# State-space heads taken two at a time on TensorE, with one mask buffer and one decay buffer more and the odd heads' differences formed on ScalarE

## The chip, the cores and the metric

One of the eight cores of a Trainium2 chip runs the whole program. The metric is the device time in microseconds (us) of one execution; lower is better. In the profile the engines are PE (TensorE), DVE (VectorE), ACT (ScalarE), POOL (GpSimd) and SP (SyncE, which here only issues DMAs); PEld is TensorE's weight load.

## The reference, cut to what matters

The program is one inference step of a two-layer decoder. The change touches the Mamba-2 state-space heads of layer 1, for a prompt of 1024 positions in 8 chunks of 128, with 16 heads of width 64, a state of 128, and 2 groups of B and C:

```python
acs = jnp.cumsum(ac, axis=2)
causal = jnp.tril(jnp.ones((lc, lc), bool))[None, None, :, :, None, None]
seg = jnp.exp(jnp.where(causal, acs[:, :, :, None] - acs[:, :, None, :], -jnp.inf))
cb = jnp.einsum('bctgn,bcsgn->bctsg', cc, bc)
y_diag = jnp.einsum('bctsg,bctsgr,bcsgrp->bctgrp', cb, seg, xc)
...
y_off = jnp.einsum('bclgn,bcgrpn,bclgr->bclgrp', cc, h_prev, jnp.exp(acs))
y = (y_diag + y_off).reshape(b, nc * lc, nh, hp)[:, :l]
```

For each head, `y_diag` needs a mask matrix for each chunk (the exponential of differences of the running sum `acs`, times `cb`), and `y_off` needs C scaled by exp(`acs`), against the state that entered the chunk. The skip term `d_skip * xs` is added afterwards.

## The kernel before

Everything is written by hand for five engines, each with its own list of instructions in program order; they meet at semaphores. Long streams of projections (line L319) surround a stage of its own for the heads, between the functions `pe_states` and `pe_gmlp`. At that time the positions' values `xdt`, the entering states `hprev`, the products C·B `cbT` (the causal triangle already applied) and the running sums `acs_n` lie in SBUF. For each head h:

- **SP** (`sp_heads`) loads the row of running sums, broadcast to all partitions, into `work[:, h % 2]`. It waits until head h-2 has been read from there.
- **ACT** (`act_heads`): `e(h)` writes exp(row) to `ce_buf[h % 2]` (L2242); it needs the row, and head h-2 to have left that buffer, that is TensorE to have finished head h-2 (`head_products`). `seg(h)` takes the exponential of the differences in place (L2246). The order in the program is `seg(h + 1)`, `e(h + 2)`.
- **POOL** (`pool_heads`) multiplies `ce_buf` by C (L2259), in one instruction of 1024 columns.
- **DVE** (`dve_heads`): `diff(h)` forms min(row - own sum, 0) with eight instructions of 128 columns (L2273) in `m_buf[h % 3]`, then the masks are multiplied by `cbT` (L2289), and after each second head `y(c)` adds the skip term to the products in PSUM (L2280). The order is `diff(h + 1)`, mask h, and `y` of the pair before after each odd head.
- **PE** (`pe_heads`): 15 products of a 128x64 stationary operand with 128 columns for each head (L2307 for the masks, L2309 for the scaled C), each of which the profile shows as two records. The even head writes PSUM partitions 0 to 63, the odd one 64 to 127: two column groups of the array. It starts a head when both `ce_ready` and `m_ready` have come for it.

In the trace names, `acc` and one slice of `hprev` are the three `m_buf`; `xbc` 8 and 9 are the two `ce_buf`; `work` holds the rows and `cbT`. When all 16 heads are done SP issues the loads of the next stage (`gv`, `sp_gmlp`), and TensorE waits for them.

One other place matters for the prediction. In the attention of layer 0, `pe_values` (L1047) also makes products of a 128x64 stationary operand with 128 columns, and it alternates between PSUM partitions 0 to 63 and 64 to 127 from one product to the next:

```python
for j in range(i + 1):
    for r in range(2):
        v0 = P * j + FD * r
        mm = pe.matmul(out_ps[head_rows(r)], proj[:, 8 + hp, v0:v0 + FD],
                       pT[:, r, j], start=(j == 0), stop=(j == i))
```

And in `act_sample_state` (L2466) ScalarE runs eight activations in a row of 128 columns each, with a scale read from a column.

Of the kernel before, what the change touches and what calls it, by code (L numbers as in the profile page):

```python
# [21 lines left out]
F32 = mybir.dt.float32  # L22
F32R = mybir.dt.float32r
I32 = mybir.dt.int32
ALU = mybir.AluOpType
ACT = mybir.ActivationFunctionType
# [5 lines left out]
P = 128  # L32
D = 1024
DC = D // P
SEQ = 1024
NT = SEQ // P
# [8 lines left out]
FH, FD = 8, 64  # L45
# [6 lines left out]
SH, SD, SN, SG = 16, 64, 128, 2  # L52
# [9 lines left out]
def hybrid_step(nc, A, O):  # L62

    with ExitStack() as ctx:
        sems = {}

        def sem(name):
            if name not in sems:
                sems[name] = ctx.enter_context(nc.semaphore(name))
            return sems[name]  # L70

        def sb(name, shape, dt=F32, at=None):
            return (at or ctx).enter_context(nc.sbuf_tensor(name, shape, dt))
# [12 lines left out]
        band = sb("band", [P, 4, P])  # L86
        suf = sb("suf", [P, DECB * NPG * FH])
        raw_w = sb("raw_w", [P, 2, DC, P])
        spl_w = sb("spl_w", [P, 2, 2, DC, P], F32R)
        ident = sb("ident", [P, P])  # L90
        ones = sb("ones", [P, P])
# [101 lines left out]
        xbc = sb("xbc", [P, 12, TOK], F32, rest)  # L193
        acc = sb("acc", [P, 2, TOK], F32, rest)
        work = sb("work", [P, 4, 1024], F32, rest)
        tail = sb("tail", [P, 12, CONVW - 1 + DECB], F32, rest)
        convT = sb("convT", [P, 12, DECB, CONVW - 1], F32, rest)
        acs_n = sb("acs_n", [P, NT, SH], F32, rest)
# [12 lines left out]
        cbT = work[:, 2:4].rearrange("p g (i n) -> p g i n", n=P)  # L211

        xs_area = ExitStack()
        xdt = sb("xdt", [P, NT, SI], F32, xs_area)
        hprev = sb("hprev", [P, NT, SI], F32, xs_area)
# [15 lines left out]
        ps = ctx.enter_context(nc.psum_tensor("ps", [P, 8, 512], F32))  # L231
# [25 lines left out]
        def step(name):  # L257
            return next(names.index(name) + 1 for names in STEPS.values() if name in names)
# [111 lines left out]
        def chain(eng, name):  # L370

            s, n = sem(name + "_chain"), chains.setdefault(name, [0])

            def then(ins):
                n[0] += 1
                ins.then_inc(s, 1)
                eng.wait_ge(s, n[0])
            return then
# [1839 lines left out]

        m_buf = [acc[:, 0, 0:SEQ], acc[:, 1, 0:SEQ], hprev[:, NT - 1]]
        ce_buf = [xbc[:, 8, 0:SEQ], xbc[:, 9, 0:SEQ]]

        def tiled(ap):
            return ap.rearrange("p (i n) -> p i n", n=P)

        def sp_heads(sp):
            sp.wait_ge(sem("state_products"), NT)
            for h in range(SH):
                if h == 1:  # L2230
                    sp.wait_ge(sem("last_stored"), 16)
                if h >= 2:
                    sp.wait_ge(sem("head_exp"), h - 1)
                    sp.wait_ge(sem("head_diff"), h - 1)
                sp.dma_start(work[:, h % 2], acs_d[h:h + 1, :].to_broadcast([P, SEQ])).then_inc(sem(f"row_loaded{h % 2}"), 16)

        def act_heads(act):
            def e(h):
                act.wait_ge(sem(f"row_loaded{h % 2}"), 16 * (FH // 2 + h // 2 + 1))
                if h >= 2:  # L2240
                    act.wait_ge(sem("head_products"), h - 1)
                act.activation(ce_buf[h % 2], work[:, h % 2], ACT.Exp).then_inc(sem("head_exp"), 1)  # L2242

            def seg(h):
                act.wait_ge(sem("head_diff"), h + 1)
                act.activation(m_buf[h % 3], m_buf[h % 3], ACT.Exp).then_inc(sem("head_seg"), 1)  # L2246
            e(0)
            e(1)
            seg(0)
            for h in range(SH):  # L2250
                if h + 1 < SH:
                    seg(h + 1)
                if h + 2 < SH:
                    e(h + 2)

        def pool_heads(pool):
            for h in range(SH):
                pool.wait_ge(sem("head_exp"), h + 1)
                pool.tensor_tensor(ce_buf[h % 2], ce_buf[h % 2], xbc[:, 10 + h // (SH // SG), 0:SEQ],  # L2259
                                   ALU.mult).then_inc(sem("ce_ready"), 1)  # L2260

        def dve_heads(dve):
            dve.wait_ge(sem("state_products"), NT)

            def diff(h):
                dve.wait_ge(sem(f"row_loaded{h % 2}"), 16 * (FH // 2 + h // 2 + 1))
                if h == 2:
                    dve.wait_ge(pe_steps, step("lastT_ready"))
                if h >= 3:
                    dve.wait_ge(sem("head_products"), h - 2)  # L2270
                for i in range(NT):
                    b = slice(P * i, P * (i + 1))
                    ins = dve.tensor_scalar(m_buf[h % 3][:, b], work[:, h % 2, b], acs_n[:, i, h:h + 1], 0.0,  # L2273
                                            ALU.subtract, ALU.min)
                ins.then_inc(sem("head_diff"), 1)

            def y(c):
                dve.wait_ge(sem("head_products"), 2 * c + 2)
                b = 2 * (c % 4)
                dve.scalar_tensor_tensor(out=xbc[:, c, 0:SEQ], in0=xbc[:, c, 0:SEQ], scalar=dskip[:, c:c + 1],  # L2280
                                         in1=ps[:, b:b + 2, :].rearrange("p a n -> p (a n)"),
                                         op0=ALU.mult, op1=ALU.add).then_inc(sem("y_ready"), 1)
            diff(0)
            for h in range(SH):
                g = h // (SH // SG)
                if h + 1 < SH:
                    diff(h + 1)
                dve.wait_ge(sem("head_seg"), h + 1)
                dve.tensor_tensor(tiled(m_buf[h % 3]), tiled(m_buf[h % 3]), cbT[:, g], ALU.mult).then_inc(sem("m_ready"), 1)  # L2289
                if h % 2 and h > 1:  # L2290
                    y(h // 2 - 1)
            y(SH // 2 - 1)

        def pe_heads(pe):
            for h in range(SH):
                c = h // 2
                rs = slice(SD * (h % 2), SD * (h % 2 + 1))
                if h == 4:
                    pe.wait_ge(act_steps, step("last_ready"))
                if h % 2 == 0 and c >= 4:  # L2300
                    pe.wait_ge(sem("y_ready"), c - 3)
                pe.wait_ge(sem("ce_ready"), h + 1)
                pe.wait_ge(sem("m_ready"), h + 1)
                for i in range(NT):
                    out = ps[rs, 2 * (c % 4) + i // 4, P * (i % 4):P * (i % 4 + 1)]
                    cs = slice(SD * h, SD * (h + 1))
                    mm = pe.matmul(out, xdt[:, i, cs], m_buf[h % 3][:, P * i:P * (i + 1)], start=True, stop=(i == 0))  # L2307
                    if i:
                        mm = pe.matmul(out, hprev[:, i - 1, cs], ce_buf[h % 2][:, P * i:P * (i + 1)], start=False, stop=True)  # L2309
                mm.then_inc(sem("head_products"), 1)  # L2310


        w_sp = xbc[:, 9, 0:GW].rearrange("p (g n) -> p g n", g=4)
# [256 lines left out]
        def _(sp):  # L2570
# [4 lines left out]
            for L in range(DEPTH):  # L2575
                if L == 0:
                    sp_memory(sp, 0)
                    sp_stream(sp, "ab_out", wo, skip=1)
                else:
                    load_pair(sp, G0["cd_z"], *cd_src("cd_z")(0))  # L2580
                    sp_cd_in(sp)
                    load_pair(sp, G0["cd_out_d"], *w_out_d(0), nk=4)
                    sp_cd_prep(sp)
                    sp_heads(sp)
                    sp_gmlp(sp)
                    sp_memory(sp, 1)
                    sp_stream(sp, "cd_out_y", w_out_y, skip=1)
                sp_mem_weights(sp, L)
                wq = square(A["w_xq"][L])
                load_pair(sp, G0[f"xq{L}"], *wq(0))  # L2590
                sp_memory_out(sp, L)
                sp_stream(sp, f"xq{L}", wq, skip=1)
                wo = square(A["w_xo"][L])
                load_pair(sp, G0[f"xo{L}"], *wo(0))
                sp_cross(sp, L)
                sp_stream(sp, f"xo{L}", wo, skip=1)
                sp_ff(sp, L)
# [155 lines left out]
```

## Time and profile before

| | |
|---|---|
| median of 3 runs | 3855.66 us (3851.53 to 3861.66) |
| the profiled execution: own time | 3853.86 us |
| the profiled execution: span | 3852.1 us |
| PE busy | 3407.9 us (88%) |
| DVE busy | 1465.0 us (38%) |
| ACT busy | 1002.0 us (26%) |
| POOL busy | 398.6 us (10%) |
| granted TensorE clock, mean | 0.945 of full speed |

The profiled execution's own time is its span and 1.8 us around it. The shares are averages over many stages with different limits; what the heads' stage waits for is read from its own stretch, 2281 to 2375 us from the start. The granted clock has two levels there, 1.2 GHz (shown as 0.50) and 2.4 GHz (1.00).

### The profile page before, as it was taken

The page shows a single profiled execution, that of the slowest core. Times are in us where ns is not written, and L with a number is a line of the kernel's source. Part 1 is how long each engine was busy: PE and PEld are TensorE (multiplying, and loading weights), DVE is VectorE, ACT ScalarE, POOL GpSimd, SP SyncE. Part 2 cuts the span into 40 slices and gives each one's busy share as a digit, 9 for nine tenths or more (in the row PEclk, how much of TensorE's full clock was granted, in tenths as well). Part 3 has the DMA queues.
Part 4 walks back from the last instruction along what each step waited for, and adds up shares of the span by engine and source line. Part 5 has one row for each costly group of instructions (what it writes and reads, how often), then busy time and mean ns, then how long its engine had stood idle before and what let it go on. Part 6 is the DMA issues. An engine that isn't in the chain of part 4 may idle for free.

```text
span 3852.1 us, 54394 instructions
## 1 busy us (share of the span) xinstructions
PE 3407.9 (88%) x21246; PEld 3188.3 (83%) x21246; DVE 1465.0 (38%) x2169; ACT 1002.0 (26%) x1311; POOL 398.6 (10%) x283
## 2 busy tenths in 40 slices
PE   7985789799989999999699966797999799999996
PEld 6973458796889999999689955696978799999996
DVE  1555444524342222223403457856144522122226
ACT  2123442423131011011313323435132311111112
POOL 1664102000200000001000033010001000000001
PEclk9987999999989999999899989899999899999997
DMA  4673641324111111111121114322261111111111
GB/s 133 205 239 120 229 146 46 115 97 165 45 31 46 44 48 45 44 44 38 47 77 60 55 52 148 126 66 85 68 225 38 33 44 44 49 44 44 44 38 56
DMA packets 366737, 319.80 MB, mean 83 GB/s; under 512 B 19681, under 2 KB 308882, under 8 KB 366212
## 3 DMA queue, kind: packets, MB, share of 16 engines
q1 hardware_dynamic: 346527, 295.66, 24.8%
q10 hardware_dynamic: 19940, 21.96, 1.7%
q8 instruction: 76, 1.25, 0.1%
q0 software_dynamic: 144, 0.52, 0.0%
q14 instruction: 50, 0.40, 0.0%
HBM read 287.69 MB, written 30.74 MB: 83 GB/s over the span
## 4 chain that ended last, share of the span: by engine, by line
PE 76%; DVE 10%; DMA 4%; issue 4%; ACT 3%; POOL 1%; SPq 1%; DVEq 0%; ACTq 0%; POOLq 0%
PE ps L319 63%; PE ps L1652 2%; PE ps L1674 1%; DVE spl_w L304 1%; PE ps L977 1%; DVE x L1447 1%; PE ps L705 1%; PE ps L1027 1%; DMA raw_w<-in_w_xv 1%; PE ps L1047 1%; PE ps L1630 1%; DVE acc L2273 1%; ACT x L1461 1%; POOL kpage L1100 1%; DVE prob L992 1%
## 5 line engine op out<-in xcount | busy, mean ns | idle before, releaser
L319 PE MATMUL ps<-xs,spl_w 128*128 128x344 f32 x12456 | 1992.4, 322 | 44.3 <-DVE spl_w L304 25.8
L319 PEld LDWEIGHTS ps<-xs,spl_w 128*128 128x128 f32 x12456 | 1986.3, 190 | 47.2 <-DVE spl_w L304 27.8
L304 DVE TENSOR_TENSOR spl_w<-raw_w,spl_w 128x1024 fp32r<-128x1024 f32 x268 | 337.6, 1260 | 759.3 <-ACT spl_w L300 754.8
L319 PE MATMUL ps<-hs,spl_w 128*128 128x344 f32 x3168 | 514.5, 325 | 27.5 <-DVE hs L1866 27.5
L319 PEld LDWEIGHTS ps<-hs,spl_w 128*128 128x128 f32 x3168 | 513.0, 193 | 29.1 <-issue 29.1
L300 ACT CAST spl_w<-raw_w 128x1024 fp32r<-128x1024 f32 x268 | 279.3, 1042 | 392.1 <-PE ps L319 360.4
L1864 DVE TENSOR_TENSOR sum_x<-sq,ps 128x1032 f32<-128x1032 f32 x44 | 54.1, 1229 | 351.4 <-PE ps L319 351.4
L1401 POOL MEMSET sum_x<- 128x1032 f32 x6 | 5.9, 982 | 1648.9 <-DVE hs L1866 1452.5
L1848 ACT CAST hs<-sum_x 128x1032 f32 (+1 forms) x44 | 46.4, 1056 | 472.1 <-DVE sum_x L1864 472.1
L1409 POOL TENSOR_TENSOR sum_x<-sum_x,x 128x1032 f32<-128x1032 f32 x48 | 116.1, 2418 | 479.8 <-DVE x L1369 187.5
L1100 POOL TENSOR_TENSOR kpage<-kpage,qb 128x1024 f32<-128x1024 f32 x64 | 155.1, 2447 | 94.4 <-DMA kpage<-in_cache_fox_k 94.3
L1369 DVE SCALAR_TENSOR_TENSOR x<-x,ps 128x1032 f32 (+1 forms) x48 | 58.9, 1228 | 267.9 <-PE ps L319 267.9
L1387 ACT ACTIVATE sq<-x 128x1032 f32 (+1 forms) x48 | 51.3, 1068 | 418.6 <-DVE x L1369 232.2
L1378 DVE TENSOR_TENSOR sum_sq<-sum_sq,sq 128x1032 f32<-128x1032 f32 x48 | 106.6, 2221 | 91.8 <-ACT sq L1387 60.6
L1844 ACT ACTIVATE sq<-ps 128x1032 f32<-128x1032 f32 x44 | 45.4, 1032 | 339.6 <-PE ps L319 334.8
L319 PE MATMUL ps<-mem_s,spl_w 128*128 128x256 f32 x768 | 101.5, 290 | 33.1 <-DVE spl_w L304 17.5
L319 PEld LDWEIGHTS ps<-mem_s,spl_w 128*128 128x128 f32 x768 | 95.8, 195 | 39.9 <-DVE spl_w L304 20.3
L1371 DVE TENSOR_TENSOR x<-x,ps 128x1032 f32 (+1 forms) x32 | 39.3, 1229 | 207.0 <-PE ps L319 207.0
L334 PE MATMUL ps<-xs,spl_w 128*128 128x344 f32 x432 | 77.3, 344 | 41.9 <-DVE xs L1465 41.8
L334 PEld LDWEIGHTS ps<-xs,spl_w 128*128 128x128 f32 x432 | 75.7, 208 | 44.3 <-issue 43.2
L1106 DVE TENSOR_REDUCE sc<-kpage 128x16 f32<-128x1024 f32 x64 | 76.7, 1216 | 54.0 <-POOL kpage L1100 53.9
L977 PE MATMUL ps<-proj 64*128 64x512 f32 (+3 forms) x192 | 48.3, 616 | 53.2 <-DVE tmax L994 52.1
(362 smaller groups left out, 2925.6 us busy)
## 6 DMA issues: line engine op xcount, KB each, us to landing
kpage<-in_cache_fox_k SPq DMA_DIRECT2D x128, 256.0 KB, 3.4
vpage<-in_cache_fox_v SPq DMA_DIRECT2D x128, 256.0 KB, 2.9
raw_w<-in_w_gate SPq DMA_DIRECT2D x44, 512.0 KB, 3.8
raw_w<-in_w_up SPq DMA_DIRECT2D x44, 512.0 KB, 3.8
mkv<-in_cache_mem_k SPq DMA_DIRECT2D x16, 1024.0 KB, 7.7
mkv<-in_cache_mem_v SPq DMA_DIRECT2D x16, 1024.0 KB, 5.1
raw_w<-in_w_down SPq DMA_DIRECT2D x32, 512.0 KB, 4.0
raw_w<-in_w_in_cd SPq DMA_DIRECT2D x28, 512.0 KB, 3.8
```

The costliest lines, as they stand in the source:

```text
L300: act.copy(spl_w[:, s, 0], raw_w[:, s]).then_inc(hi_ready, 1)
L304: dve.tensor_tensor(spl_w[:, s, 1], raw_w[:, s], spl_w[:, s, 0].bitcast(F32), ALU.subtract).then_inc(lo_ready, 1)
L319: mm = pe.matmul(ps[:, 3 * s + t, 0:width], spl_w[:, s, a, k], part[:, k, width * t:width * (t + 1)], start=(k == 0 and step == 0), stop=( ...
L334: mm = pe.matmul(ps_set[s][:, t], spl_w[:, s, a, k], act_in[:, b, k, TB * t:TB * (t + 1)], start=(k == 0 and step == 0), stop=(k == DC - 1 ...
L977: mm = pe.matmul(score_ps[r][:, k0:k1], proj[rows, hp, P * i:P * (i + 1)], proj[rows, 4 + hp, k0:k1], start=True, stop=True)
L1100: pool.tensor_tensor(kpage[:, slot], kpage[:, slot], qb[:, b % 2].unsqueeze(1).to_broadcast([P, 2, FW]), ALU.mult).then_inc(sem("keys_mult ...
L1106: dve.tensor_reduce(sc[:, b, :, g:g + 2].rearrange("p h g -> p g h"), kpage[:, slot].rearrange("p g (h d) -> p g h d", h=FH), AX.X, ALU.ad ...
L1369: ins = dve.scalar_tensor_tensor(out=xm, in0=xm, scalar=ALPHA, in1=ps_set[s], op0=ALU.mult, op1=ALU.add)
L1378: dve.tensor_tensor(sum_sq[:], sum_sq[:], sq[:], ALU.add).then_inc(sem("sq_used"), 1)
L1409: pool.tensor_tensor(sum_x[:], sum_x[:], chunk(x, 2 * i + s), ALU.add).then_inc(sem("sum_x_ready"), 1)
L1652: mm = pe.matmul(xo_ps[:, 2 * h + dc], mem_n[:, a, MD * h + P * dc:MD * h + P * (dc + 1)], pTx[:, i % 2, 2 * h + a], start=(a == 0), stop= ...
L1864: dve.tensor_tensor(blocks(sum_x[:]), blocks(sq[:]), ps_set[1], ALU.mult).then_inc(set_free[1], 1)
```

## The change

It has three parts. The heads are given to TensorE in pairs: one wait for both heads of a pair, then for each chunk the products of the even and the odd head in turn. There are four `m_buf` and three `ce_buf`, where there were three and two; the new ones lie in `head_too`, 8 KB for each partition that share their place with the half of `spl_w` that is not in use in this stage, so that no other buffer moves. And for odd heads the differences are no longer formed on DVE but on ACT, by `drop(h)`: eight activations Relu(own sum - row), whose exponential is then taken with scale -1.

```diff
+        under_w = ExitStack()
+        sb("beside_spl_w", [P, 2, DC, P], F32R, under_w)
+        head_too = sb("head_too", [P, 2, SEQ], F32, under_w)
+        under_w.close()
...
-        m_buf = [acc[:, 0, 0:SEQ], acc[:, 1, 0:SEQ], hprev[:, NT - 1]]
-        ce_buf = [xbc[:, 8, 0:SEQ], xbc[:, 9, 0:SEQ]]
+        m_buf = [acc[:, 0, 0:SEQ], acc[:, 1, 0:SEQ], hprev[:, NT - 1], head_too[:, 0]]
+        ce_buf = [xbc[:, 8, 0:SEQ], xbc[:, 9, 0:SEQ], head_too[:, 1]]
...
-                    sp.wait_ge(sem("head_diff"), h - 1)
+                    sp.wait_ge(sem("head_diff"), h // 2)
...
-                if h >= 2:
-                    act.wait_ge(sem("head_products"), h - 1)
-                act.activation(ce_buf[h % 2], work[:, h % 2], ACT.Exp).then_inc(sem("head_exp"), 1)
+                if h >= 3:
+                    act.wait_ge(sem("head_products"), h - 2)
+                act.activation(ce_buf[h % 3], work[:, h % 2], ACT.Exp).then_inc(sem("head_exp"), 1)
+
+            def drop(h):
+                act.wait_ge(sem(f"row_loaded{h % 2}"), 16 * (FH // 2 + h // 2 + 1))
+                if h >= 4:
+                    act.wait_ge(sem("head_products"), h - 3)
+                for i in range(NT):
+                    b = slice(P * i, P * (i + 1))
+                    ins = act.activation(m_buf[h % 4][:, b], work[:, h % 2, b], ACT.Relu, bias=acs_n[:, i, h:h + 1], scale=-1.0)
+                then(ins)
...
             def seg(h):
-                act.wait_ge(sem("head_diff"), h + 1)
-                act.activation(m_buf[h % 3], m_buf[h % 3], ACT.Exp).then_inc(sem("head_seg"), 1)
+                if h % 2 == 0:
+                    act.wait_ge(sem("head_diff"), h // 2 + 1)
+                act.activation(m_buf[h % 4], m_buf[h % 4], ACT.Exp, scale=-1.0 if h % 2 else 1.0).then_inc(sem("head_seg"), 1)
+            then = chain(act, "act")
             e(0)
+            drop(1)
             e(1)
             seg(0)
             for h in range(SH):
+                if h + 2 < SH and h % 2:
+                    drop(h + 2)
                 if h + 1 < SH:
                     seg(h + 1)
...
-                if h + 1 < SH:
+                if h + 1 < SH and h % 2:
                     diff(h + 1)
...
-            for h in range(SH):
-                c = h // 2
+            for c in range(SH // 2):
...
-                pe.wait_ge(sem("ce_ready"), h + 1)
-                pe.wait_ge(sem("m_ready"), h + 1)
+                pe.wait_ge(sem("ce_ready"), 2 * c + 2)
+                pe.wait_ge(sem("m_ready"), 2 * c + 2)
...
                 for i in range(NT):
-                    out = ps[rs, 2 * (c % 4) + i // 4, P * (i % 4):P * (i % 4 + 1)]
-                    cs = slice(SD * h, SD * (h + 1))
-                    mm = pe.matmul(out, xdt[:, i, cs], m_buf[h % 3][:, P * i:P * (i + 1)], start=True, stop=(i == 0))
+                    for h in (2 * c, 2 * c + 1):
+                        mm = pe.matmul(of(i, h), xdt[:, i, SD * h:SD * (h + 1)], m_buf[h % 4][:, P * i:P * (i + 1)],
+                                       start=True, stop=(i == 0))
                     if i:
-                        mm = pe.matmul(out, hprev[:, i - 1, cs], ce_buf[h % 2][:, P * i:P * (i + 1)], start=False, stop=True)
-                mm.then_inc(sem("head_products"), 1)
+                        for h in (2 * c, 2 * c + 1):
+                            mm = pe.matmul(of(i, h), hprev[:, i - 1, SD * h:SD * (h + 1)], ce_buf[h % 3][:, P * i:P * (i + 1)],
+                                           start=False, stop=True)
+                            if i == NT - 1:
+                                mm.then_inc(sem("head_products"), 1)
```

What ScalarE issues from the start of the stage, before (the two at `xbc<-work` are `e(0)` and `e(1)`, `acc<-acc` and `hprev<-hprev` are `seg`):

```order
L2242 ACTIVATE xbc<-work 128x1024 x2
L2246 ACTIVATE acc<-acc 128x1024 x2
L2242 ACTIVATE xbc<-work 128x1024
L2246 ACTIVATE hprev<-hprev 128x1024
L2242 ACTIVATE xbc<-work 128x1024
L2246 ACTIVATE acc<-acc 128x1024
```

The same place in the change, where L2246 is now `e`, L2254 the eight of `drop`, and L2260 `seg`:

```order
L2246 ACTIVATE xbc<-work 128x1024
L2254 ACTIVATE acc<-work,acs_n 128x128 x8
L2246 ACTIVATE xbc<-work 128x1024
L2260 ACTIVATE acc<-acc 128x1024 x2
L2246 ACTIVATE head_too<-work 128x1024
L2254 ACTIVATE head_too<-work,acs_n 128x128 x8
L2260 ACTIVATE hprev<-hprev 128x1024
L2246 ACTIVATE xbc<-work 128x1024
L2260 ACTIVATE head_too<-head_too 128x1024
L2246 ACTIVATE xbc<-work 128x1024
```

A `drop` now stands ahead of the `seg` of each even head and the `e` of each odd one. No load of an activation table stands between them in either program.

TensorE at its first head, before (L2307 mask products, L2309 scaled-C products):

```order
L2307 MATMUL ps<-acc,xdt 64x128 x2
L2309 MATMUL ps<-xbc,hprev 64x128
L2307 MATMUL ps<-acc,xdt 64x128
L2309 MATMUL ps<-xbc,hprev 64x128
L2307 MATMUL ps<-acc,xdt 64x128
```

And in the change, where L2325 is the mask product and L2329 that of the scaled C:

```order
L2325 MATMUL ps<-acc,xdt 64x128 x4
L2329 MATMUL ps<-xbc,hprev 64x128 x2
L2325 MATMUL ps<-acc,xdt 64x128 x2
L2329 MATMUL ps<-xbc,hprev 64x128 x2
L2325 MATMUL ps<-acc,xdt 64x128 x2
```

Each product of the even head is now followed by the odd head's, in the other column group.

VectorE in the middle of the stage, before (L2289 masks, L2280 `y`, L2273 `diff`):

```order
L2289 TENSOR_TENSOR acc<-acc,work 128x1024
L2280 SCALAR_TENSOR_TENSOR xbc<-xbc,dskip,ps 128x1024
L2273 TENSOR_SCALAR hprev<-work,acs_n 128x128 x8
L2289 TENSOR_TENSOR acc<-acc,work 128x1024
L2273 TENSOR_SCALAR acc<-work,acs_n 128x128 x8
```

And in the change (L2307 masks, L2298 `y`, L2291 `diff`):

```order
L2291 TENSOR_SCALAR acc<-work,acs_n 128x128 x8
L2307 TENSOR_TENSOR head_too<-head_too,work 128x1024
L2298 SCALAR_TENSOR_TENSOR xbc<-xbc,dskip,ps 128x1024
L2307 TENSOR_TENSOR acc<-acc,work 128x1024
L2291 TENSOR_SCALAR hprev<-work,acs_n 128x128 x8
```

One `diff` is left for each pair, and it stands ahead of the odd head's mask.

## Rows read from the trace of the kernel before

**Rows 1.** The stage after its first pair: us, busy us of each engine, granted clock.

```profile
2304.20:2374.15 69.95, 50.98 (x421) 48.56 (x420) 66.68 (x119) 26.27 (x26) 34.44 (x14) 0.95 0.25 88
```

(In this order: PE, PEld, DVE, ACT, POOL.)

**Rows 2.** Waits, 2280 to 2376 us: total, times, longest.

```profile
ACT xbc L2242 <- PE ps L2309: 43.7, 14, 5.8
```

**Rows 3.** Timeline of one pair: start, duration, engine, instruction.

```profile
2341.45 1.21 DVE L2289 TENSOR_TENSOR acc<-acc,work 128x1024 f32<-128x1024 f32 x1
2341.55 1.06 ACT L2242 ACTIVATE xbc<-work 128x1024 f32<-128x1024 f32 x1 [2.99 <-PE ps L2309]
2342.52 1.04 ACT L2246 ACTIVATE acc<-acc 128x1024 f32<-128x1024 f32 x1
2342.58 1.27 DVE L2280 SCALAR_TENSOR_TENSOR xbc<-xbc,dskip,ps 128x1024 f32<-128x1024 f32 x1
...
2342.69 2.37 POOL L2259 TENSOR_TENSOR xbc<-xbc 128x1024 f32<-128x1024 f32 x1 [2.62 <-ACT xbc L2242]
2343.77 2.74 DVE L2273 TENSOR_SCALAR hprev<-work,acs_n 128x128 f32<-128x128 f32 x8
...
2346.43 1.21 DVE L2289 TENSOR_TENSOR acc<-acc,work 128x1024 f32<-128x1024 f32 x1
...
2347.49 2.38 POOL L2259 TENSOR_TENSOR xbc<-xbc 128x1024 f32<-128x1024 f32 x1 [2.44 <-ACT xbc L2242]
2347.75 3.58 DVE L2273 TENSOR_SCALAR acc<-work,acs_n 128x128 f32<-128x128 f32 x8
...
2351.35 1.06 ACT L2242 ACTIVATE xbc<-work 128x1024 f32<-128x1024 f32 x1 [2.99 <-PE ps L2309]
```

**Rows 4.** Timeline of the last head: a mask product beside POOL.

```profile
2367.08 2.37 POOL L2259 TENSOR_TENSOR xbc<-xbc 128x1024 f32<-128x1024 f32 x1 [2.44 <-ACT xbc L2242]
2367.98 2.55 DVE L2289 TENSOR_TENSOR acc<-acc,work 128x1024 f32<-128x1024 f32 x1 [0.75 <-ACT acc L2246]
```

**Rows 5.** TensorE's stretches of work and of waiting, with the granted clock (PEclk).

```profile
2295.77:2300.20 4.43, 4.43 (x22) 0.51 0.29 109
...
2304.20:2306.48 2.28, 0.03 (x1) 1.00 0.49 156
2306.48:2310.20 3.72, 3.72 (x20) 0.56 0.35 133
...
2314.70:2317.34 2.64, 0.03 (x1) 0.96 0.32 115
2317.34:2320.50 3.16, 3.16 (x15) 0.50 0.46 162
...
2333.00:2336.46 3.46, 3.46 (x30) 1.00 0.48 152
2336.46:2338.00 1.54, 0.00 (x2) 1.00 0.02 5
```

**Rows 6.** Timeline of PE in layer 0's attention: alternating column groups (L1047).

```profile
335.51 1.12 PE L1047 MATMUL ps<-pT,proj 128*64 128x128 f32 x8
...
341.79 1.55 PE L1047 MATMUL ps<-pT,proj 128*64 128x128 f32 x12
...
384.16 1.75 PE L1047 MATMUL ps<-pT,proj 128*64 128x128 f32 x28
...
392.73 1.97 PE L1047 MATMUL ps<-pT,proj 128*64 128x128 f32 x32
```

**Rows 7.** Timeline of ACT: eight activations of 128 columns.

```profile
2439.80 2.44 ACT L2466 ACTIVATE acc<-work,sdt 128x128 f32<-128x128 f32 x8
```

**Rows 8.** Timeline at the stage's start and end, and the rows' loads.

```profile
2281.74 1.66 DVE L2273 TENSOR_SCALAR acc<-work,acs_n 128x128 f32<-128x128 f32 x8 [0.59 <-DMA work<-acs_d]
...
2290.73 1.06 ACT L2242 ACTIVATE xbc<-work 128x1024 f32<-128x1024 f32 x1 [5.83 <-DMA work<-acs_d]
...
2374.17 0.90 SPq L2335 DMA_DIRECT2D gv<-spill_d  x2
...
DMA to landing us min/median/max: 3.3/3.6/5.1
```

More of the change, by code:

```diff
@@ L2258, in pool_heads @@
                 pool.wait_ge(sem("head_exp"), h + 1)
-                pool.tensor_tensor(ce_buf[h % 2], ce_buf[h % 2], xbc[:, 10 + h // (SH // SG), 0:SEQ],
+                pool.tensor_tensor(ce_buf[h % 3], ce_buf[h % 3], xbc[:, 10 + h // (SH // SG), 0:SEQ],
                                    ALU.mult).then_inc(sem("ce_ready"), 1)
@@ L2268, in diff @@
                     dve.wait_ge(pe_steps, step("lastT_ready"))
-                if h >= 3:
-                    dve.wait_ge(sem("head_products"), h - 2)
+                if h >= 4:
+                    dve.wait_ge(sem("head_products"), h - 3)
                 for i in range(NT):
                     b = slice(P * i, P * (i + 1))
-                    ins = dve.tensor_scalar(m_buf[h % 3][:, b], work[:, h % 2, b], acs_n[:, i, h:h + 1], 0.0,
+                    ins = dve.tensor_scalar(m_buf[h % 4][:, b], work[:, h % 2, b], acs_n[:, i, h:h + 1], 0.0,
                                             ALU.subtract, ALU.min)
@@ L2285, in dve_heads @@
                 g = h // (SH // SG)
-                if h + 1 < SH:
+                if h + 1 < SH and h % 2:
                     diff(h + 1)
                 dve.wait_ge(sem("head_seg"), h + 1)
-                dve.tensor_tensor(tiled(m_buf[h % 3]), tiled(m_buf[h % 3]), cbT[:, g], ALU.mult).then_inc(sem("m_ready"), 1)
+                dve.tensor_tensor(tiled(m_buf[h % 4]), tiled(m_buf[h % 4]), cbT[:, g], ALU.mult).then_inc(sem("m_ready"), 1)
                 if h % 2 and h > 1:
@@ L2294, in pe_heads, with of @@
         def pe_heads(pe):
-            for h in range(SH):
-                c = h // 2
-                rs = slice(SD * (h % 2), SD * (h % 2 + 1))
-                if h == 4:
+            for c in range(SH // 2):
+                if c == 2:
                     pe.wait_ge(act_steps, step("last_ready"))
-                if h % 2 == 0 and c >= 4:
+                if c >= 4:
                     pe.wait_ge(sem("y_ready"), c - 3)
-                pe.wait_ge(sem("ce_ready"), h + 1)
-                pe.wait_ge(sem("m_ready"), h + 1)
+                pe.wait_ge(sem("ce_ready"), 2 * c + 2)
+                pe.wait_ge(sem("m_ready"), 2 * c + 2)
+                def of(i, h):
+                    return ps[SD * (h % 2):SD * (h % 2 + 1), 2 * (c % 4) + i // 4, P * (i % 4):P * (i % 4 + 1)]
                 for i in range(NT):
-                    out = ps[rs, 2 * (c % 4) + i // 4, P * (i % 4):P * (i % 4 + 1)]
-                    cs = slice(SD * h, SD * (h + 1))
-                    mm = pe.matmul(out, xdt[:, i, cs], m_buf[h % 3][:, P * i:P * (i + 1)], start=True, stop=(i == 0))
+                    for h in (2 * c, 2 * c + 1):
+                        mm = pe.matmul(of(i, h), xdt[:, i, SD * h:SD * (h + 1)], m_buf[h % 4][:, P * i:P * (i + 1)],
+                                       start=True, stop=(i == 0))
                     if i:
-                        mm = pe.matmul(out, hprev[:, i - 1, cs], ce_buf[h % 2][:, P * i:P * (i + 1)], start=False, stop=True)
-                mm.then_inc(sem("head_products"), 1)
+                        for h in (2 * c, 2 * c + 1):
[3 more added lines that the diff above has]
+                                mm.then_inc(sem("head_products"), 1)
         w_sp = xbc[:, 9, 0:GW].rearrange("p (g n) -> p g n", g=4)
```

## The prediction

> **What bounds the stage now.** The change stays inside the heads' stage, so I looked first at that stretch, then at its waits, then at single pairs in the timeline. After the first pair the other seven take 69.95 us, 10.0 us each, and DVE is busy for 66.68 of them, TensorE for 50.98, ACT for 26.27, POOL for 34.44 [rows 1]. DVE looks like the bound. But part of what it shows as busy is standing still. Eight `diff` instructions with nothing beside them take 1.66 us [rows 8]; beside POOL they take 2.74 and 3.58, and both times they end 1.45 us after POOL does (2342.69 + 2.37 = 2345.06, and 2346.51; 2349.87, and 2351.33) [rows 3]. The last mask takes 2.55 instead of 1.21, and ends 1.1 after POOL [rows 3, 4]. `y`, which reads PSUM, takes its 1.27 while POOL runs [rows 3]. So POOL's product, the diffs and the masks take turns. Two products (4.75), two diffs (3.1, their pitch without the last end) and two masks (2.3) make 10.1 us for a pair; from one `e` to the one two heads later it is 2351.35 - 2341.55 = 9.8 [rows 3]. That queue is the bound; the 43.7 us in which ACT waits for TensorE [rows 2] are the other side of it, since `e(h)` needs the buffer of head h-2 and TensorE is late only because its masks are.
>
> **What the change does to each pair.** *TensorE's work.* A pair has 60 records. One head after the other, 30 records take 3.46 us at full clock [rows 5]. Where column groups alternate, four records more cost 1.97 - 1.75 = 0.22 us, 0.055 each; at half clock (1.55 - 1.12) / 4 = 0.108 [rows 6]. A pair at full clock is then 60 x 0.055 + 0.2 for the last to drain = 3.5 us instead of 6.9; at half clock throughout 60 x 0.108 + 0.3 = 6.8.
>
> This is where a rule speaks against the change. The Trainium skill (TensorE: Matmul & The Clock Gate, The mechanism) says that a weight load overlaps products in flight only when its row group differs, and here both heads use all 128 rows, so every load would stand in line; by it the pair would keep the time of two heads in turn, which is the second rival below. The same rows of layer 0's attention use all 128 rows too and run at 0.055, so the trace does not agree, and the sum goes by the trace.
>
> *TensorE's gap.* There are three `ce_buf`, and a pair frees two of them only at its end. `e(2c)` runs ahead into the third, but `e(2c+1)` needs the buffer of head 2c-2, thus pair c-1 done. `diff(2c+2)` needs it too (`m_buf`, four) and stands on DVE ahead of the mask of head 2c+1, and behind that mask is the start of pair c. So once a pair is done, eight diffs (1.55), POOL's product of the odd head (2.37) and the odd mask (1.21) follow, and these three take turns, in whichever order; `e` (1.06) lies beside the diffs. With 0.1 for the hand-over at either end (POOL starts 0.08 after `e` ends [rows 3]) that is 5.2 us in which TensorE has nothing. Before, its gaps were 1.54 [rows 5]. This is the price of giving both heads at once: their products no longer lie beside the next head's masks.
>
> *The clock.* At gaps of 1.54 us the granted clock stays full; after the gaps of 2.28 and 2.64 us the work begins at half clock, for most of 3.72 and for 3.16 us, and 4.43 us at the stage's start [rows 5]. A gap of 5.2 is longer than any of these, so I expect the half clock at the start of each pair and take 3.4 us for it: 32 records at 0.108, the other 28 at 0.055, and 0.2: 5.1 us. Bounds: 3.5 (no half clock) and 6.8 (all of it).
>
> *Other circles.* `e(2c-1)` frees the row: 0.1 and 3.6 us to land [rows 8], `drop(2c+1)` 2.44 [rows 7], `seg` 1.0, `e` 1.06: 8.2 us. The same sum with 5.1 to land is 9.7. Both are under 10.3, so the drops (2.44 each; Relu itself is in no row of before, the range for it is 8 x 0.2 to 8 x 0.4) cost nothing at this pace. ACT's own sum is 2 x 1.0 + 2 x 1.0 + 2.4 = 6.4 [rows 3, 7], DVE's without waits 1.55 + 2.3 + 1.2 = 5.1. The new buffers move nothing.
>
> *The sum.* A pair takes 5.1 + 5.2 = 10.3 instead of 10.0. The first one: row 1 lands at 2290.73 [rows 8]; drop and `e` end at 2294.2; POOL until 2296.6; then mask 0, diffs, mask 1 (1.2 + 1.55 + 1.2, less the overlap of their ends) give 2300.2, where TensorE began at 2295.77 [rows 5] but with one head. It ends at 2305.3 (before 2304.2). Six more at 10.3 give 2367.1. The last pair has no diff behind it, so `e` comes into the open: gap 4.9, 10.0, and the end is at 2377.1. Before it was just ahead of the next loads, 2374.17 [rows 8], on which the next stage hangs as before. Difference: +2.9 us. On the profiled execution's own time, 3853.86, that is 3856.8; that execution lay 1.8 under the median of 3855.66, so for the median 3858.6. I say **3858**. About 0.3% (11.6 us) is what a measurement of this kernel can tell from no change.
>
> **The rivals.** (A) *The clock stays full in the gaps.* Pair 3.5 + 5.2 = 8.7, end at 2300.2 + 3.5 + 6 x 8.7 + 8.4 = 2364.3: 9.9 us less, 3846. Against it: both gaps over 2 us lost the clock. (B) *The column groups don't overlap*, so the records keep 0.11 and 0.21 (15 in 3.16) [rows 5]. Pair: 16 in 3.4 us, 44 x 0.11, 0.2 = 8.4; period 13.6; end at 2300.2 + 8.4 + 81.6 + 13.3 = 2403.5: +29, 3885, slower. Only rows 6 speak against it, but plainly. (C) *The half clock lasts the whole pair.* Period 6.8 + 5.2 = 12.0, end 2300.2 + 6.8 + 72 + 11.7 = 2390.7: +16.5, 3872. It decides for slower (over 11.6) when the half clock lasts about 5.7 us of each pair, not 3.4, since each us of it costs half a us. 4.43 was the longest seen. (D) *The products of POOL and DVE don't hold each other up here.* Gap 0.1 + 1.06 + 0.1 + 2.37 + 0.1 = 3.7, period 8.8; with a first start some 2.5 earlier the end is near 2364.5: -10, 3846. Against it are rows 3 and 4. With A as well only the circle over the row's load is left, 8.2 to 9.7: end 2297.7 + 3.5 + 7 x 8.2 = 2358.6, -15.6, 3840, faster.
>
> The Trainium skill (SBUF — State Buffer, Who interferes with whom) has the rule against D: a DVE instruction with two SBUF inputs, or in a two-port mode, and a GpSimd one that reads SBUF exclude one another. It adds that one with at most one SBUF input does not; the trace agrees for `y`.
>
> **How the numbers follow.** Forecast 0.62 (its own range 3853 to 3865: half clock of 2.5 to 4.4 us for each pair, landing up to 5.1). A 0.1, D 0.06, A with D 0.05, C 0.1, B 0.04, and 0.03 for something slower that I don't see. Forecast, A and D lie within 0.3% save for their edges. Faster takes A with D and the low edge of A and D: 0.1. Slower takes B, C's upper half, and the rest: 0.14. Same: 0.76. The range 3846 to 3868 takes in the forecast and most of A and D, and leaves out B, most of C, and A with D.
>
> **What would show it.** TensorE's 60 records of a pair without a pause, pitch 0.055 at full clock (B: 0.11). Gaps near 5.2 us before each pair, ended by the odd mask or POOL's product (D: 3.7). A granted clock in the stage well under the 0.95 of now, near 0.7, with the first 3 to 4 us of each pair at 0.5 (A: 1.00; C: 0.5). DVE's busy time falls from 66.68 us by about 7 diffs with their standing, yet the stage isn't shorter. Pairs 10.3 us apart. The prediction fails if ACT isn't held to pair c-1 as I read it, if the waits for the rows turn out longer with `drop` behind them, or if TensorE's clock recovers at another pace.

## The result, and the profile after

The changed kernel takes 3884.55 us (median of 4 runs, 3880.15 to 3887.41) where the kernel before, with one more run, takes 3853.60: ratio 1.0073, with a 95% interval of 1.0056 to 1.0090. That is slower by 0.7%, some 28 us (22 to 35 by the interval), where 3858 and no difference clear of noise were forecast, and it lies outside the range.

The page after, its first lines:

```profile
span 3881.9 us, 54392 instructions
## 1 busy us (share of the span) xinstructions
PE 3394.2 (87%) x21246; PEld 3177.9 (82%) x21246; DVE 1456.2 (38%) x2105; ACT 1020.9 (26%) x1375; POOL 396.1 (10%) x283
```

No engine has more work than before, save ACT with 19 us. The time went into waiting. The stage of the heads, counted from the eight transposes ahead of it (2281.20 before, 2287.84 now) to the issue of the next stage's loads (2374.17 [rows 8], 2405.75 now), takes 117.91 us instead of 92.97: 24.9 us more. After it both programs need the same, 1477.9 and 1476.2 us. What is left of the difference of the two profiled spans is the stage's start, 6.6 us later; over the twelve profiled executions of this study it falls anywhere from 2278.0 to 2288.6 with the same instructions up to there, so nothing here ties it to the change.

The same stretch as [rows 1], after the first pair, then waits over the whole stage (2281 to 2410 us), as in [rows 2]:

```profile
2314.52:2405.70 91.18, 43.01 (x421) 41.51 (x420) 59.86 (x68) 40.72 (x74) 30.27 (x13) 0.64 0.18 64
```

```profile
PE ps L2325 <- DVE acc L2307: 42.2, 4, 20.5
ACT xbc L2246 <- PE ps L2329: 26.7, 5, 5.7
PE ps L2325 <- DVE head_too L2307: 26.5, 4, 7.2
```

Seven pairs take 91.18 us, 13.0 each, where they took 10.0. TensorE is busy for less (43.01, before 50.98) at a clock of 0.64 (before 0.95), and over the whole stage it waits 68.7 us for VectorE's masks: 20.5 ahead of the first pair, 48.2 between the pairs. VectorE shows as busy for 60 of 91 us, part of which is standing still, so its own work isn't the bound.

The timeline of one pair after, from the end of TensorE's work on the pair before it (start, duration, engine), which answers to [rows 3]:

```profile
2340.81 1.06 ACT L2246 ACTIVATE xbc<-work 128x1024 f32<-128x1024 f32 x1 [5.11 <-PE ps L2329]
2340.82 5.86 DVE L2291 TENSOR_SCALAR acc<-work,acs_n 128x128 f32<-128x128 f32 x8 [3.86 <-PE ps L2329]
...
2341.94 2.36 POOL L2277 TENSOR_TENSOR xbc<-xbc 128x1024 f32<-128x1024 f32 x1 [8.62 <-ACT xbc L2246]
2342.72 1.04 ACT L2246 ACTIVATE head_too<-work 128x1024 f32<-128x1024 f32 x1
2344.25 2.35 POOL L2277 TENSOR_TENSOR head_too<-head_too,xbc 128x1024 f32<-128x1024 f32 x1
2345.27 2.45 ACT L2254 ACTIVATE acc<-work,acs_n 128x128 f32<-128x128 f32 x8 [1.51 <-DMA work<-acs_d]
2346.60 1.21 DVE L2307 TENSOR_TENSOR head_too<-head_too,work 128x1024 f32<-128x1024 f32 x1
```

`e(7)` and `e(8)` are the ACT lines at 2340.81 and 2342.72. POOL makes two products in a row: at 2341.94 that of head 7, which the coming pair needs, and at 2344.25 that of head 8, which only the pair after it needs. VectorE's eight differences start at 2340.82 and take 5.86 us instead of 1.66: six are through before the first product starts, the seventh takes 2.38 us beside the first product and the eighth 2.38 us beside the second. The mask of head 7 starts at 2346.60, the very moment POOL's second product ends. TensorE starts at 2347.96.

TensorE's stretches of the eight pairs, with the granted clock (PEclk), as in [rows 5], and one of the gaps:

```profile
2309.53:2314.52 4.99, 4.99 (x60) 0.69 0.27 103
2321.76:2327.45 5.69, 5.69 (x60) 0.60 0.23 85
2334.68:2340.73 6.05, 6.04 (x60) 0.56 0.21 79
2347.96:2354.19 6.23, 6.23 (x60) 0.55 0.24 79
2361.42:2367.74 6.32, 6.32 (x60) 0.54 0.20 75
2374.98:2381.34 6.36, 6.36 (x60) 0.53 0.19 72
2388.59:2394.98 6.39, 6.39 (x60) 0.53 0.01 3
2399.76:2405.70 5.94, 5.94 (x60) 0.58 0.00 0
```

```profile
2340.73:2347.96 7.23, 0.00 (x0) 0.68 0.22 78
```

The gap ahead of each of the pairs 1 to 6 is 7.23 to 7.25 us. The pairs take 47.97 us in all, 6.0 each. At two levels of clock, a granted 0.69 over 4.99 us means 3.1 us at half clock, and 0.53 over 6.39 us means 6.0.

### The profile page after: what moved, and what is told of

It is laid out like the page before. It is cut to its first block, busy times and chain, and to the rows that moved or that the text cites. A ratio compares the mean times of both kernels' runs of the same rounds, so it can differ in the third digit from the quotient of the medians.

```text
span 3881.9 us, 54392 instructions
## 1 busy us (share of the span) xinstructions
PE 3394.2 (87%) x21246; PEld 3177.9 (82%) x21246; DVE 1456.2 (38%) x2105; ACT 1020.9 (26%) x1375; POOL 396.1 (10%) x283
## 4 chain that ended last, share of the span: by engine, by line
PE 76%; DVE 10%; DMA 4%; issue 4%; ACT 3%; POOL 1%; SPq 1%; DVEq 0%; ACTq 0%; POOLq 0%
PE ps L323 63%; PE ps L1656 2%; PE ps L1678 1%; POOL kpage L1104 1%; DVE spl_w L308 1%; PE ps L1634 1%; PE ps L981 1%; PE ps L338 1%; PE ps L709 1%; DMA raw_w<-in_w_xv 1%; PE ps L2325 1%; DMA vpage<-in_cache_fox_v 1%; PE ps L1031 1%; PE ps L1051 1%; ACT x L1465 1%
```

## The experiments

Theory T: the gap is as long as the queue of GpSimd's products with VectorE's differences and masks, and it holds two products, not one. Its rivals: R, the gap is the loading of rows and ScalarE's drops; H, the half clock (1.2 GHz, 0.50 in the rows) is what costs; V, the bound is VectorE's own work. The times are medians; each ratio is against the kernel before on the same chip. "Stage" is counted as above (92.97 before, 117.91 in the change). The times scatter by about 6 us either way, and the traces show the stage's start moving by 10.6. A stage is read from one profiled execution, so no run tells how it scatters; inside a trace the gaps repeat within 0.03 us wherever the same things end them.

**GpSimd's product of an even head after the masks of the pair before it.**

```diff
                 pool.wait_ge(sem("head_exp"), h + 1)
+                if h % 2 == 0 and h:
+                    pool.wait_ge(sem("m_ready"), h)
                 pool.tensor_tensor(ce_buf[h % 3], ...
```

> The change, with one wait more on GpSimd: the product of an even head starts only when the masks of the pair before it are done. Theory T (the gap before each pair is 7.23 us because GpSimd makes two products in a row, 2.35 each, the one that the pair needs and the next pair's, while VectorE's differences and the odd mask stand still): the gap falls by one product to about 5.2, a pair takes 10.3 to 11.3 instead of 13.4, and the stage is 14 to 19 us shorter than in the change; 3853 to 3870 us. Rival R (the gap is the loading of rows and ScalarE's drops behind them, or hand-overs): the gap stays at 7 and the time at 3885. Rival H (the half clock is what costs): the gap stays, time within 4 us of 3885.

Measured: 3856.95 us, ratio 1.0000 (0.9991 to 1.0009), stage 96.28. VectorE, GpSimd and TensorE's stretches in its trace:

```profile
2341.05 3.75 DVE L2293 TENSOR_SCALAR hprev<-work,acs_n 128x128 f32<-128x128 f32 x8 [1.01 <-PE ps L2331]
2344.72 1.21 DVE L2309 TENSOR_TENSOR acc<-acc,work 128x1024 f32<-128x1024 f32 x1
```

```profile
2342.17 2.35 POOL L2279 TENSOR_TENSOR xbc<-xbc 128x1024 f32<-128x1024 f32 x1 [3.93 <-ACT xbc L2246]
2346.07 2.37 POOL L2279 TENSOR_TENSOR xbc<-xbc 128x1024 f32<-128x1024 f32 x1 [1.55 <-DVE acc L2309]
```

```profile
2340.96:2346.07 5.11, 0.00 (x0) 0.99 0.36 116
2346.07:2351.18 5.11, 5.11 (x60) 0.67 0.25 92
```

The differences stand still for one product (3.75 us) and not for two, the mask follows at once, and the second product starts together with TensorE. Gap 5.11, work 5.11, a pair each 10.24 us. One wait on an engine that is idle for most of the stage gives back 21.6 of the stage's 24.9 us: 12.6 in the six gaps, 7.3 in the pairs' work (40.7 us instead of 47.97, with less of it at half clock) and 1.7 ahead of the first pair. T holds for the gap. R falls, since neither a row nor a drop was touched; H falls as what lengthened the gap, but the clock has its share in the loss.

**Columns in series within the pair.**

```diff
+                for h in (2 * c, 2 * c + 1):
+                    for i in range(NT):
...
+                mm.then_inc(sem("head_products"), 2)
```

> The change, with TensorE doing the even head of a pair whole and then the odd one, both counted as done at the end. If alternating column groups overlap as read (0.055 us a record at full clock), without it a pair's products take 3.4 to 4 us longer (60 x 0.11 instead of 60 x 0.055, less what a warmer clock returns): 25 to 31 us more over the stage, 3907 to 3918 us. If alternating brings nothing here: 3885.

Measured: 3908.80 us, ratio 1.0141 (1.0123 to 1.0159), stage 138.27. One pair and the gap behind it:

```profile
2314.82:2323.86 9.04, 9.04 (x60) 0.70 0.13 50
...
2323.86:2331.13 7.27, 0.00 (x1) 0.73 0.27 81
```

The gap is the change's, the work 7.7 to 9.3 us instead of 5.0 to 6.4: 20.4 us more over the stage, less than the 25 to 31 expected there, while the median lies at the lower end of its 3907 to 3918. (The profiled execution, 3898.42, is the fastest of the four, so its stage may be short of the others'.) Records in alternating column groups do overlap, and in the change that is worth these 20.4 us.

**All differences on VectorE.** The calls of `drop` are taken out, `seg` waits for `head_diff` of each head, and `dve_heads` calls `diff(h + 1)` for each head.

> The change, with the odd heads' differences back on VectorE; pairs and buffers stay. Theory T: VectorE's odd differences fall where TensorE works and VectorE is idle, so the gap stays 7.2 and the time within 4 us of 3885. Rival R (ScalarE's drops or the rows they wait for set the pace): the gap falls to 5 or less and 10 us or more come back, 3875 or less. Rival V (VectorE is the bound, and the move to ScalarE is what relieves it): slower by 10 us or more.

Measured: 3881.65 us, ratio 1.0066 (1.0050 to 1.0083), stage 115.92. GpSimd and VectorE in its trace, then one of the gaps:

```profile
2338.14 2.35 POOL L2273 TENSOR_TENSOR xbc<-xbc 128x1024 f32<-128x1024 f32 x1 [8.61 <-ACT xbc L2246]
2338.20 4.67 DVE L2287 TENSOR_SCALAR acc<-work,acs_n 128x128 f32<-128x128 f32 x2
2340.45 2.34 POOL L2273 TENSOR_TENSOR head_too<-head_too,xbc 128x1024 f32<-128x1024 f32 x1
...
2345.12 1.65 DVE L2287 TENSOR_SCALAR acc<-work,acs_n 128x128 f32<-128x128 f32 x8
```

```profile
2336.93:2344.16 7.23, 0.01 (x1) 0.68 0.24 78
```

The odd head's differences (2345.12) take 1.65 us with nothing in their way, at a time when VectorE waited in the change. In the paired form the move to ScalarE neither costs nor gains anything clear (2.0 us of the stage the other way). The gap is the change's, without a drop in it. R falls, and so does V.

**Heads singly, with the change's buffers and drops.** `pe_heads` is that of before, with `h % 4` and `h % 3` for the buffers.

> The change without the pairs: TensorE takes head after head as before, with the buffers and ScalarE's drops of the change. Theory T puts the loss on the pairs alone (they free buffers only at their end, and leave TensorE empty meanwhile): then half of the differences are off the queue of GpSimd's products, differences and masks, about 1.5 us a pair, less what else binds; a pair takes 9.0 to 9.8 us instead of 9.8 to 10.0, and the time is 3844 to 3852, 2 to 9 us under before. If the drops or the buffers cost something: 3860 or more.

Measured: 3848.59 us, ratio 0.9979 (0.9969 to 0.9989), stage 88.55. So the buffers and the drops together are a gain of 4.4 us of the stage against before, and giving the heads in pairs costs 29.4. (The profiled execution is the slowest of the eleven; by the ratio of the times the gain is 8 us. Which of buffers and drops brings it, no run tells apart.)

**Half a product on GpSimd.** This kernel leaves out the product by C for the second half of each decay buffer, so its output is not the program's.

```diff
-                pool.tensor_tensor(ce_buf[h % 3], ce_buf[h % 3], xbc[:, 10 + h // (SH // SG), 0:SEQ],
+                pool.tensor_tensor(ce_buf[h % 3][:, 0:SEQ // 2], ce_buf[h % 3][:, 0:SEQ // 2], xbc[:, 10 + h // (SH // SG), 0:SEQ // 2],
```

> The change, with GpSimd multiplying only the first 512 of the 1024 columns by C (the other half of the decay buffer stays without C). Theory T (two whole products of GpSimd lie in the gap, 2 x 2.35): each is about 1.1 us shorter, the gap falls from 7.23 to between 4.3 and 5.3 us, the half clock lasts less long, and the time is 3853 to 3870. If only one product were in the gap, as I had forecast: 1.1 us less a pair, about 3873 to 3877. If GpSimd isn't in it: 3885.

Measured: 3859.16 us, ratio 1.0013 (1.0003 to 1.0022), stage 97.36.

TensorE's stretches, then GpSimd's two half products and VectorE's mask:

```profile
2336.34:2340.39 4.05, 0.01 (x2) 0.85 0.41 126
2340.39:2346.59 6.20, 6.20 (x60) 0.55 0.26 89
```

```profile
2337.56 1.27 POOL L2277 TENSOR_TENSOR xbc<-xbc 128x512 f32<-128x512 f32 x1 [6.43 <-ACT xbc L2246]
2339.45 1.92 POOL L2277 TENSOR_TENSOR xbc<-xbc 128x512 f32<-128x512 f32 x1 [0.63 <-ACT xbc L2246]
```

```profile
2339.03 1.21 DVE L2307 TENSOR_TENSOR acc<-acc,work 128x1024 f32<-128x1024 f32 x1
```

The gap falls by 3.2 us, a little more than expected, to 4.05: the first product is over 0.6 us before the second can start, VectorE ends its differences and begins the mask in between, and now it is the second product that stands still (1.92 us for 1.27). But a pair still takes 6.20 us of work, though the gap is shorter than in the first experiment, where it took 5.11. The clock falls in the last stretch of the gap here (0.85 over it), where in the first experiment it was full almost to the gap's end (0.99), and half clock takes 5.6 us of the work instead of 3.3, though pairs come at the same pitch of 10.24 to 10.25 us in both. So the length of the half clock doesn't follow from the gap alone.

**A filler that keeps the clock up.**

```diff
+                if c:
+                    for n in range(24):
+                        pe.matmul(ps[:, 2 * (c % 4), P * (n % 4):P * (n % 4 + 1)], ident[:], ident[:], start=True, stop=True)
                 pe.wait_ge(sem("ce_ready"), 2 * c + 2)
```

> The change, with 24 products of the identity with itself ahead of TensorE's wait for each pair from the second on (they write a bank that the pair then starts anew). At full clock they take 24 x 0.22 = 5.3 us and end inside the gap of 7.23. If the half clock stretches a pair from 3.5 to the 5.0 to 6.4 us seen, the clock is now full when a pair starts, its products take 3.5 us, and a pair takes 10.8 us instead of 13.4: 15 to 20 us back, 3864 to 3870, with the gap between the pairs' own work unchanged at 7.2. If the half clock is not the cause of the stretch: 3885 or more.

Measured: 3866.99 us, ratio 1.0025 (1.0013 to 1.0038), stage 101.47. A wait, a pair's work, the filler behind it:

```profile
2338.75:2340.44 1.69, 0.01 (x1) 1.00 0.14 24
2340.44:2344.03 3.59, 3.59 (x61) 1.00 0.39 137
2344.03:2349.49 5.46, 5.46 (x48) 1.00 0.31 99
```

The clock stays full, and the same 60 records take 3.50 us (the 3.59 of the window, with its 61 records, take in the filler's first). From one pair to the next it is 10.75 us, with the gap between the pairs' own work as in the change, 7.25. The filler gives back 16.4 us of the change's stage, though the first pair, which has none ahead of it, still takes 5.4 us, and ahead of the last pair the filler outlasts the gap by 0.7. The half clock is real, a second cost, but not what lengthened the gap.

**The product by C on VectorE, heads in pairs.**

```diff
+                dve.wait_ge(sem("head_exp"), h + 1)
+                dve.tensor_tensor(ce_buf[h % 3], ce_buf[h % 3], xbc[:, 10 + g, 0:SEQ], ALU.mult).then_inc(sem("ce_ready"), 1)
                 dve.wait_ge(sem("head_seg"), h + 1)
```

> The change, with the products by C on VectorE ahead of each mask, and none on GpSimd. Theory T: nothing stands still any more; the gap is the hand-overs, the diffs (1.55), one product and the mask (1.2 each), 4.0 us, and with some half clock a pair takes 9.0 to 9.6 us: 3846 to 3856. If the 7.2 us had another cause than GpSimd's turns: VectorE has 2.4 us more to do in each pair and the time is 3885 or more.

Measured: 3860.50 us, ratio 1.0007 (0.9998 to 1.0017), stage 95.34.

```profile
2337.46:2343.37 5.91, 5.91 (x60) 0.58 0.26 85
2343.37:2347.54 4.17, 0.01 (x1) 0.80 0.35 134
```

The gap came out as T has it, 4.17 us, though VectorE has 2.4 us more to do. The time missed the upper end of the expectation by 4.5 us: a pair's work went up from 4.9 to 6.3 us over the stage, 5.9 in the pair shown, the half clock again.

**The same with heads singly**: GpSimd makes no products, and `pe_heads` is as in the fourth experiment.

> Heads singly with the change's buffers and drops, and the products by C on VectorE, none on GpSimd. Before's stage was bound by the turns of GpSimd's products with VectorE's diffs and masks (10 us a pair); with the products on VectorE its own work is 2 x 1.2 more but nothing stands still: 1.5 + 4 x 1.15 + 1.2 = 7.3 us a pair, TensorE's is 6.9 with gaps, the circle over the row's load and ScalarE's drop 8.2. A pair at 7.6 to 8.3: 3836 to 3846, faster than before by 10 to 20. If the drops or ScalarE's order bind more: about 3848, as with the product on GpSimd.

Measured: 3840.06 us, ratio 0.9963 (0.9949 to 0.9976), stage 77.71. A pair takes 7.9 to 8.3 us at full clock. In the middle of the stage ScalarE waits for the row ahead of each drop, 1.5 to 2.0 us, which is the circle that the prediction had counted at 8.2.

**The odd head's exponential ahead of its drop**, on top of that. SP then waits for the drop too before it loads the row anew.

```diff
-                if h + 2 < SH and h % 2:
-                    drop(h + 2)
                 if h + 1 < SH:
                     seg(h + 1)
                 if h + 2 < SH:
                     e(h + 2)
+                if h + 2 < SH and h % 2:
+                    drop(h + 2)
```

> The kernel with heads singly and the products by C on VectorE, with ScalarE's e of an odd head now ahead of its drop (SP then waits for the drop too before it loads the row anew). If the circle row, drop, seg, e, row (8.2 us, the DMA wait seen ahead of each drop) sets that kernel's pair of 8.2 us, a pair now falls to 7.0 to 7.6 us, near VectorE's 7.3, and the time to 3832 to 3838. If VectorE or TensorE set it: no change, 3840.

Measured: 3836.36 us, ratio 0.9938 (0.9925 to 0.9952), stage 74.70. An odd head's exponential with its drop behind it, the odd head's exponential of the next pair, and the middle of the stage (PE, PEld, DVE, ACT, POOL, clock):

```profile
2337.48 1.06 ACT L2248 ACTIVATE head_too<-work 128x1024 f32<-128x1024 f32 x1 [0.88 <-DMA work<-acs_d]
2338.45 2.43 ACT L2256 ACTIVATE head_too<-work,acs_n 128x128 f32<-128x128 f32 x8
...
2344.47 1.06 ACT L2248 ACTIVATE xbc<-work 128x1024 f32<-128x1024 f32 x1 [0.52 <-PE ps L2329]
```

```profile
2322.44:2361.87 39.43, 37.49 (x330) 35.34 (x330) 36.08 (x58) 29.85 (x58) 0.00 (x0) 1.00 0.31 107
```

A pair takes 7.3 us, the first of the stretch 7.7. TensorE is busy for 95% of the stretch and VectorE for 92%, both near their own work. Of the versions tried this is the fastest, 0.6% under before.

**Pairs, the product on VectorE, and a filler of 14 products.**

> Heads in pairs, products by C on VectorE, and 14 products of the identity with itself in each gap (3.1 us of the 4.17). With the clock kept full a pair's products take 3.5 us instead of 4.9 to 6.3, so a pair takes 7.7 to 8.4 (the circle over the row and the drop is 8.2) instead of 10.1: 12 to 16 us under the same kernel without the filler, 3842 to 3850, level with heads singly. If the clock isn't what stretches the pairs: 3860.

Measured: 3846.10 us, ratio 0.9963 (0.9949 to 0.9977), stage 82.66. A pair's work in its trace:

```profile
2343.19:2346.69 3.50, 3.50 (x61) 1.00 0.29 119
```

The stage is 12.7 us shorter than without the filler: with the clock kept full, pairs too beat the kernel before. The work gives back more than that, 16.3 us; but the gaps, 3.7 to 4.5 us without the filler, are now 3.7 to 5.8. In the waits the even mask stands for its exponential up to 1.9 us, that exponential is behind a drop on ScalarE, and the drop waits for its row up to 2.0. So pairs come 8.6 us apart, a little over the 7.7 to 8.4 expected.

## Why the prediction was wrong

The step that failed is this one: "So once a pair is done, eight diffs (1.55), POOL's product of the odd head (2.37) and the odd mask (1.21) follow, and these three take turns, in whichever order". There was a fourth in the queue, which the sum put at nothing. A pair's end frees two `ce_buf`, one for `e(2c+1)` and one for `e(2c+2)`. The latter ends 1.9 us after the former, while POOL is still at work on the first product; POOL goes on with the second at once, and of VectorE's instructions no more than one difference gets through between the two. I had seen that VectorE stands still beside POOL, and had put the next pair's even product where TensorE works, since nothing needs it earlier; but nothing held it back, and it stood ready. The measured parts of the gap are 1.2 to POOL's start, 4.66 for its two products, 1.21 for the mask and 0.15 to TensorE's start: 7.23.

The second step that was off is a size: "I expect the half clock at the start of each pair and take 3.4 us for it".

The account of the 24.9 us against my 2.9 (stage):

- six gaps of 7.23 instead of 5.2: 12.2 us. This is the fault above.
- the pairs' work 47.97 us instead of 8 x 5.1: 7.2 us. The mechanism (a long gap, then half clock) was right; its size was low, 3.4 us of half clock where 3.1 to 6.0 came. Rival C, with half clock throughout and 6.8 us a pair, had the clock too slow, but lay about as near to the 6.0 measured as the forecast.
- the first pair starts 21.7 us after the stage's beginning instead of 19.0: 2.7 us. Most of it is the fault again: POOL's product of head 2 stands ahead of the second mask, and `diff(2)` takes 3.74 us beside it. With that product held back it takes 1.65, and the pair starts 20.0 us after the beginning.

Together 22.1; with 0.1 less in the last gap (4.78 instead of 4.9) that is the difference. With the fourth member of the queue held back, the first experiment gives what the sum was made for: gap 5.11 (5.2, or 5.3 if its own terms are added up), work 5.11 (5.1), stage 96.28 (2.9 over 92.97 is 95.9), time 3857 (3858). For the gap this bears the reading out. That the work agrees too is in part luck: at the shorter gaps of the half products and of the product on VectorE it took 5.9 to 6.2.

Point by point. *The bound before* was right: half of the differences off the queue brings 4.4 us with heads singly, and taking GpSimd's products off it brings 10.8 more. *The records* were right: 60 in 3.50 us at full clock, as forecast. The rule that the prediction weighed against the change (TensorE: Matmul & The Clock Gate, The mechanism, in the Trainium skill) would have had each weight load stand in line, as all of them use all rows; the trace doesn't agree here either, at 3.50 us for a pair against 6.9 for two heads in turn. The series experiment shows what the latter looks like in the change's gaps, 7.7 to 9.3 us. *The drops* cost nothing in the paired form, as said; each eight take 2.45. *The rivals*: the time came out where B was, 3885, but not by B, whose place was TensorE's records; none of them named what happened. The sign "gaps near 5.2 us before each pair (D: 3.7)" is what gives it away: 7.23 was in neither.

What stays open is when the clock falls and how long the half clock lasts. The work took 5.11 us at gaps of 5.11, but 6.20 at gaps of 4.05, and 5.9 at 4.17. The trace of before held a warning: the prediction says of its gaps that "both gaps over 2 us lost the clock", but there is a third, and behind it the clock was full:

```profile
2325.60:2328.21 2.61, 0.00 (x1) 1.00 0.23 85
2328.21:2331.67 3.46, 3.46 (x30) 1.00 0.35 133
```

No run here tells what sets it, and a forecast for such a stage should carry the whole span from 3.5 to 6.4 us a pair.

## What to carry to other kernels

When one engine's instruction keeps another's from running, list every instruction that is ready in that interval, also those that nobody needs yet: what has no wait can come at the worst time, and here one wait on a mostly idle engine was worth 22 us. Doing two things at once on one engine halved its work here (3.50 us for a pair, 6.9 before), but if both are handed over and given back together, what lay beside its work before lies between two pieces of work now; count the gap first and the work second. And where an engine's clock falls in such gaps, the halved work is partly paid back: here 3.5 us of work took 5 to 6.4.

## What the runs showed that I had not expected

- GpSimd goes from one product to the next with hardly a turn for VectorE: two differences, which take 0.28 us each when nothing is beside them, took 2.38 us each, one beside each product, and the mask stood behind both. When the next product isn't ready at once, VectorE gets in (half products: gap 4.05, with the mask ahead of the second product).
- Products of the identity in a gap are worth more than they cost: 24 in each of seven gaps made the stage 16.4 us shorter.
- VectorE does the product by C in 1.22 us, GpSimd in 2.35, and here VectorE alone does the work of both in less time than the two of them beside one another: the stage with heads singly takes 77.71 us instead of 88.55.
